# Row transfers of the last state-space quarter shared by two queues, and the mixing products spread out

## The diff under test

Four things are changed. The 16 row transfers of quarter 3 are split: SyncE issues 8 and GpSimd the other 8, counted on a semaphore of their own. GpSimd issues the weight of branch A (`Wpa`) behind them, where it was issued ahead. In the mixing stage the products of a head are placed between units of `ub` head 3, as banks come free, and the four y products and the sample's y product of quarter 0 come last; ScalarE's and VectorE's lists follow this order. In the early gates the chunk products 12 to 15 and the transposes 14 and 15 come one unit later, one half of a widening copy moves behind gate 0, and the transposes of `Bb` move from behind gate 19 to behind gate 18.

```diff
-G_CHUNK = {2: [8], 3: [9], 4: [10, 11], 9: [12], 10: [13], 11: [14, 15]}
-G_TURN = {0: [8], 1: [9], 2: [10], 3: [11], 7: [12], 8: [13], 9: [14], 10: [15]}
+G_CHUNK = {2: [8], 3: [9], 4: [10, 11], 10: [12, 13], 11: [14], 12: [15]}
+G_TURN = {0: [8], 1: [9], 2: [10], 3: [11], 7: [12], 8: [13], 10: [14], 11: [15]}
 G_WITHIN = {2: [4, 5], 3: [6, 7], 9: [8, 9], 10: [10, 11], 15: [12, 13, 14, 15]}
-G_WIDEN_C = {7: (2, 0), 8: (2, 1), 12: (3, 0), 13: (3, 1)}
+G_WIDEN_C = {0: (1, 1), 7: (2, 0), 8: (2, 1), 12: (3, 0), 13: (3, 1)}
...
+        ld_yp = sem("ld_yp")
...
-                    for jj in range(4):
+                    for jj in range(4 if qt < 3 else 2):
                         sp.dma_start(out=yT[32 * q4:32 * q4 + 32, qt, jj * 512:jj * 512 + 512],
                                      in_=yS[q4][32 * jj:32 * jj + 32, :]).then_inc(ld_y[qt], 16)
...
             load(Wglu, "w_glu", 0, ld_wglu)
+            g.wait_ge(pe_done, at("pe", "Y", 15))
+            for q4 in range(4):
+                g.wait_ge(act_done, at("act", "Y", 12 + q4))
+                for jj in (2, 3):
+                    g.dma_start(out=yT[32 * q4:32 * q4 + 32, 3, jj * 512:jj * 512 + 512],
+                                in_=yS[q4][32 * jj:32 * jj + 32, :]).then_inc(ld_yp, 16)
+            g.wait_ge(pe_done, at("pe", "Ys", 3))
+            g.wait_ge(ld_y[3], 128)
+            g.wait_ge(ld_yp, 128)
             g.wait_ge(act_done, at("act", "CAx", 3))
             load(Wpa, "w_pa", 0, ld_wpa)
-            g.wait_ge(pe_done, at("pe", "Ys", 3))
-            g.wait_ge(ld_y[3], 256)
             load(Wga[0], "w_in", 1536, ld_wga[0])
...
             tick(s5b, 2600)
+            v_sample()
             for h in range(2):
                 mix(h, 0)
                 mix(h, 1)
-            v_sample()
             mix(2, 0)
             mix(2, 1)
-            join()
-            tick(s5b, 1024)
             mix(3, 0)
...
-            for q in range(4):
+            for q in range(3):
                 t_out(q)
+            u_gate(3, 0, 4)
+            t_out(3)
+            u_gate(3, 1, 7)
+            widen_B(2, (1,))
+            for u in range(2, 5):
+                u_gate(3, u, 7 if u % 2 else 4)
             for q in range(4):
                 y_out(q)
             ys_out(0)
-            widen_B(2, (1,))
-            for u in range(5):
-                u_gate(3, u, 7 if u % 2 else 4)
-                if u == 0:
-                    widen_C(1, (0,))
-            widen_C(1, (1,))
+            widen_C(1, (0,))
...
             within(2)
+            mix_behind(1, 1)
+            heads(3, 0)
+            mix_behind(2, 0)
             within(3)
-            y_in(0)
-            mix_behind(1, 1)
-            for q in range(1, 4):
+            mix_behind(2, 1)
+            heads(3, 1)
+            mix_behind(3, 0)
+            heads(3, 2)
+            mix_behind(3, 1)
+            heads(3, 3, 4)
+            for q in range(4):
                 y_in(q)
             y_sample(0)
-            mix_behind(2, 0)
-            heads(3, 0)
-            mix_behind(2, 1)
-            heads(3, 1, 2, 3, 4)
-            mix_behind(3, 0)
-            mix_behind(3, 1)
...
+                if i == 18:
+                    t.wait_ge(act_done, at("act", "Y", 15))
+                    for qt in range(4):
+                        for r in range(2):
+                            j = t.transpose(PSH[4][:, (2 * qt + r) * 128:(2 * qt + r) * 128 + 128],
+                                            Bb[:, r, 4 * qt:4 * qt + 4, :].rearrange("p a b -> p (a b)"), identb)
+                    done(j, "BT")
```

More of the change, by code:

```diff
@@ L40 @@
 G_WIDEN_B = {5: (3, 0), 6: (3, 1)}
-G_WIDEN_C = {7: (2, 0), 8: (2, 1), 12: (3, 0), 13: (3, 1)}
[L43 to L46, removed]
+G_WIDEN_C = {0: (1, 1), 7: (2, 0), 8: (2, 1), 12: (3, 0), 13: (3, 1)}
+USE4 = [("LTo", q) for q in range(8)] + [("ub", 2, 1), ("ub", 2, 3), ("T", 1), ("ub", 3, 0), ("T", 3), ("ub", 3, 2), ("ub", 3, 4), ("Y", 1), ("Y", 3)]
+USE4 += [("LTo", 8), ("LTo", 9), ("LTo", 10), ("T", 5), ("LTo", 11), ("T", 7), ("Y", 5), ("Y", 7), ("LTo", 12), ("LTo", 13), ("T", 9),
+         ("LTo", 14), ("T", 11), ("LTo", 15), ("Y", 9), ("Y", 11), ("T", 13), ("T", 15), ("Y", 13), ("Y", 15)]
+USE7 = [("us",), ("ub", 2, 0), ("ub", 2, 2), ("ub", 2, 4), ("T", 0), ("T", 2), ("ub", 3, 1), ("ub", 3, 3), ("Y", 0), ("Y", 2), ("Ys", 0)]
 USE7 += [x for qt in range(1, 4) for x in (("T", 4 * qt), ("T", 4 * qt + 2), ("Y", 4 * qt), ("Y", 4 * qt + 2), ("Ys", qt))]
@@ L1109, in branches @@
                     for qt in range(4):
-                        v.wait_ge(ld_y[qt], 256)
+                        v.wait_ge(ld_y[qt], 256 if qt < 3 else 128)
+                    v.wait_ge(ld_yp, 128)
                 stt(merged[:, m, t0:t0 + n], other, 2.0, mgt[1][:, 0:n], ALU.mult, ALU.add)
@@ L1580, in _ @@
                     rho_out(2 if i == 5 else 3)
-            s.wait_ge(pe_done, at("pe", "BT"))
-            copy(BT.rearrange("p a b c -> p (a b c)"), PSH[4])
-            act.mark("BT")
+                if i == 18:
+                    s.wait_ge(pe_done, at("pe", "BT"))
+                    copy(BT.rearrange("p a b c -> p (a b c)"), PSH[4])
+                    act.mark("BT")
             i = 5 * NEARLY
@@ L1886, in _ @@
             for qt in range(4):
-                t.wait_ge(ld_y[qt], 256)
+                t.wait_ge(ld_y[qt], 256 if qt < 3 else 128)
+            t.wait_ge(ld_yp, 128)
             for u, (t0, n) in enumerate(UNITS):
```

## What the kernel has to compute

```python
z = x @ w_in + b_in
u_a, z_b, gate_a, gate_b = jnp.split(z, ...)
y_a, hT_re, hT_im = s5_mixer(u_a, h0_re, h0_im, ...)      # scan, y = Re(C h) + D u, gelu,
                                                          # then y * sigmoid(y @ w_glu + b_glu)
u_b, v_b = jnp.split(jax.nn.gelu(z_b), 2, axis=-1)
v_b = layer_norm(v_b, sgu_ln_g, sgu_ln_b)
y_b = u_b * spatial_mix(v_b, sgu_w, sgu_b)                # 4 heads, 128-position chunks
merged = (jax.nn.sigmoid(gate_a) * (y_a @ w_branch_a)
          + jax.nn.sigmoid(gate_b) * (y_b @ w_branch_b))
mix = merged @ w_out + b_out
x1 = layer_norm(DN_ALPHA * x + mix, ln1_g, ln1_b)
...                                                       # feed-forward part, second norm
```

## The kernel as it stood

| what | value |
|---|---|
| median of 3 runs | 1001.75 us (999.79 to 1165.44) |
| the profiled execution, its own time | 999.34 us |
| the profiled execution, span of its slowest core | 997.8 us |
| spans of the 8 cores | 993.9 to 997.8 us |
| granted TensorE clock, by core | 0.983 to 0.986 of full speed |
| busy: PE / DVE / ACT / POOL | 93% / 66% / 32% / 11% |
| chain that ended last: PE / DVE / issue / DMA / POOL / ACT | 76% / 9% / 5% / 3% / 3% / 3% |

### Its profile

The page is one execution under the profiler, slowest core; times in us unless marked ns, Lnnn a source line. Parts: engine busy times, 40 slices in busy tenths (PEclk is TensorE's granted clock), DMA queues, the critical chain, the costliest instruction groups (busy, mean ns, idle before and its releaser), DMA issues.

```text
span 997.8 us, 17262 instructions; the slowest of 8 cores (993.9 to 997.8 us)
## 1 busy us (share of the span) xinstructions
PE 929.5 (93%) x5341; PEld 484.9 (49%) x5426; DVE 658.0 (66%) x1080; ACT 318.9 (32%) x480; POOL 111.8 (11%) x193
## 2 busy tenths in 40 slices
PE   2998889897899999899999999999999999999996
PEld 1455455454454446544444444444444445775444
DVE  8699678872655667366754676744767864864577
ACT  4647674753422113333001342001331011542100
POOL 2017500002000210000200110100201100100003
PEclk9999999898999999899999999999999999999998
DMA  9955497443999993587243494233592333576202
GB/s 152 182 108 86 67 127 105 86 85 68 160 113 179 160 109 61 170 252 232 71 141 108 123 296 159 85 127 96 152 307 93 109 103 96 156 251 198 104 1 87
DMA packets 59517, 133.92 MB, mean 134 GB/s; under 512 B 8227, under 2 KB 17699, under 8 KB 57574
## 3 DMA queue, kind: packets, MB, share of 16 engines
q1 hardware_dynamic: 50982, 95.91, 30.8%
q0 software_dynamic: 8448, 36.91, 26.4%
HBM read 156.73 MB, written 27.64 MB: 185 GB/s over the span
## 4 chain that ended last, share of the span: by engine, by line
PE 76%; DVE 9%; issue 5%; DMA 3%; POOL 3%; ACT 3%; SPq 1%; DVEq 1%; POOLq 0%; ACTq 0%
PE psa L1637 50%; PE psb L1637 25%; DMA Wu<-w_in 2%; DVE k L651 1%; DVE strm L660 1%; DVE lst L676 1%; PE psa L1955 1%; DMA ring<-sc_w_up 1%; POOL vrs L552 1%; SPq L414 1%; POOL vrs L556 1%; DVE strm L651 1%; DVE merged L660 1%; DVE yT L660 1%; POOL vrs L554 1%
## 5 line engine op out<-in xcount | busy, mean ns | idle before, releaser
L1637 PE MATMUL psa<-x1T,ring 128*128 128x512 bf16 (+1 forms) x1264 | 226.4, 338 | 3.3 <-DVE x1T L664 0.9
L1637 PE MATMUL psb<-ring,hid 128*128 128x512 bf16 x876 | 199.6, 379 | 1.5 <-issue 0.3
L1637 PEld LDWEIGHTS psa<-x1T,ring 128*128 128x128 bf16 x1280 | 121.6, 98 | 107.6 <-issue 7.3
L651 DVE TENSOR_TENSOR hid<-rl 128x512 bf16<-128x512 f32 (+1 forms) x160 | 93.9, 587 | 82.1 <-ACT rl L1391 79.5
L1391 ACT ACTIVATE rl<-psa,cst 128x512 f32<-128x512 f32 (+1 forms) x160 | 96.7, 604 | 136.9 <-PE psa L1637 113.8
L1637 PEld LDWEIGHTS psb<-ring,hid 128*128 128x128 bf16 x896 | 86.4, 98 | 104.2 <-issue 2.8
L1391 ACT ACTIVATE pgt<-pgt 128x512 f32<-128x512 f32 (+1 forms) x34 | 21.4, 630 | 268.9 <-DVE pgt L651 268.9
L1391 ACT ACTIVATE sig<-psa,bhalf 128x512 f32<-128x512 f32 (+1 forms) x100 | 60.3, 604 | 136.6 <-PE psa L1637 129.8
L1637 PE MATMUL psa<-xJ,Wgb 128*128 128x512 bf16 (+1 forms) x310 | 63.5, 348 | 3.7 <-DVE vb L651 2.9
L660 DVE SCALAR_TENSOR_TENSOR mgt<-sig,psa 128x512 f32<-128x512 f32 (+1 forms) x60 | 35.0, 584 | 44.1 <-PE psa L1637 34.8
L1637 PE MATMUL psa<-xJ,Wga 128*128 128x512 bf16 (+1 forms) x315 | 61.5, 337 | 2.4 <-DVE yT L660 2.2
(11 more groups left out here) (217 smaller groups left out, 1162.2 us busy)
## 6 DMA issues: line engine op xcount, KB each, us to landing
ring<-sc_w_up SPq DMA_DIRECT2D x128, 256.0 KB, 4.5
ring<-sc_w_down SPq DMA_DIRECT2D x112, 256.0 KB, 3.7
sc_w_up<-w_up POOLq DMA_DIRECT2D x8, 1024.0 KB, 10.2
sc_w_down<-w_down POOLq DMA_DIRECT2D x16, 512.0 KB, 26.7
strm<-x_tok SPq DMA_DIRECT2D x16, 512.0 KB, 7.3
o_y<-strm SPq DMA_DIRECT2D x15, 512.0 KB, 5.8
wlast<-sc_w_down SPq DMA_DIRECT2D x16, 256.0 KB, 5.6
xJ<-xT POOLq DMA_DIRECT2D x3, 1024.0 KB, 25.8
```

The lines of the kernel that those rows point to most:

```text
L651: did(v.tensor_tensor(out=out, in0=a, in1=b, op=op).then_inc(dve_done, 1))
L1637: return t.matmul(out, lhsT=lhsT, rhs=rhs, start=start, stop=stop, **kw)
```

## Expected

TensorE was taken to bound the kernel. The terms, 4.0 (GLU) + 2.9 (mixing) - 0.7 - 0.7, summed to 5.5 us off, and the forecast was 995 us, range 988 to 1002.

## Measured

The edit cost 1.3% of the run time.

| what | before | after |
|---|---|---|
| median, us | 1003.07 (4 runs) | 1015.53 (4 runs, 1010.01 to 1016.14) |
| ratio to before | | 1.013 (95% interval 1.0112 to 1.0149) |
| span of the slowest core in the profile, us | 997.8 | 1013.3 |
| spans of the 8 cores, us | 993.9 to 997.8 | 1000.8 to 1013.3 |

A forecast was written before the change was run, and what follows sets the result against it.

The forecast's parts named there:

- The end of mixing: End of mixing: TensorE's 2.91 us wait for VectorE's eviction of head 3 was to go.
- the 2.91 us go: End of mixing: with y products last, TensorE has some 5 us of work during VectorE's eviction, so the 2.91 us wait goes.
- The 0.7 us: Near gates 0 and 1: one more widening copy on ScalarE gives back about 0.7 us.
- Gate 9: At gate 9: the 1.98 us idle time only changes its name, to ScalarE's copy, and costs up to 1 us more.
- The GLU: Ahead of the GLU: sharing quarter 3's transfers starts it near 239.7 us instead of 243.66, 4.0 us off the path.
- The branch weight: GpSimd's queue, ahead of gate weights: issued near 239.7 us, first gate weight lands near 256, wanted near 258, no wait.
- everything behind it passes the gain on: Behind the summed gains: everything is a chain of TensorE work that passes the 5.5 us on.
- The strongest way to no gain: Shared queue: first gate weight 25 us after 240, gates near 265 instead of 262.3, mixing gain eaten, 1002 us.

## Looking back

### Why the prediction was wrong

The prediction was 995 us, with a range to 1002; the kernel took 1015.53 us, 1.013 times the time before. (5.5 us off the 1001.75 us of before are 996.3 and not 995; that is not what made it wrong.)

**The main cause is a transfer, and the prediction did not look at it.** Its sum had no term for it, so it stood at nothing, without a reason. The mixing order puts the four y products of quarter 0 (the first four of 16 groups of the state-space mixer) last. They end some 8 us later, and so the 16 DMAs of 32 KB that SyncE issues to carry their result out of the four `yS` buffers start at 145.7 us and not at 137.4 us (core 0). There they run beside four casts of `w_up`, DMAs of 1 MB each that GpSimd issues one after the other; before, only the last of the 16 met the cast of 156.0 us, and none a later one. The last transfer lands at 184.6 us; before, it landed at 166.5 us. ScalarE needs the buffers for the next quarter near 170 us. It waited 15.75 us, and TensorE 14.5 us on that core, the slowest, and 4.7 to 12.0 us on the others. With the mixing order alone in the kernel before, the slowest of cores 4 to 7 took 1013.0 us instead of 1000.4. With the change whole and the last three casts held back until these transfers had landed, it took 999.4. The first shows that this part is sufficient for the loss, the second that the late start by itself costs nothing that shows, only where it meets the casts: in the second the transfers started no earlier, and the last was issued 17.6 us after the first instead of 29.4 us.

The Trainium skill, "DMA: Bandwidth & Descriptors", section "Issuing engines are not separate DMA queues", says that DMAs started by different engines run on the same 16 DMA engines and interleave. The trace agrees: SyncE's 32 KB transfer lands in 1.9 us in the median once GpSimd's casts are held, and in 7.5 us with the casts as they were. The same page, section "Queues, rings and completion order", says that each DMA engine takes turns between queues by packets; no run here shows the order of packets.

**The end of mixing** was said to gain 2.91 us, because TensorE gets work to fill its wait for VectorE. The wait did go, but on core 4 TensorE's waits from 118 to 162 us come to 5.0 us after and 4.8 us before: there are new ones of 1.3 us on VectorE between the heads, 0.8 us more on ScalarE, and 1.0 us on the gate weight, which lands only at 149.1 us. The first gate product began at 148.0 us as the mean of the eight cores, and before at 147.4. The whole package of mixing order and later chunk products (12 and 15 alone are later; 13 and 14 keep their units), with the casts held, measured nothing: 997.8 us with it, 997.13 us without. So the step "the 2.91 us go" was wrong in size, by all of it: a wait that is filled is not a gain where the next one stands close behind. The 0.7 us that the prediction gave back for one more widening copy of ScalarE did not show either: TensorE's waits on ScalarE's `LT` near gates 0 and 1 come to 0.8 us before and after.

**Gate 9** was said to change the name of its wait and to cost up to 1 us more. It did: 3.4 us on ScalarE's copy, after 1.98 and 0.32 us before, 1.1 us more on core 4.

**The GLU** (the products with `w_glu`, which read `yT`) was said to start 4.0 us earlier at equal arrival, as SyncE and GpSimd issue 8 of quarter 3's 16 transfers each. That was right: its wait for the transfers fell from 5.62 to 0.96 us, and with this part alone, and the branch weight left ahead, the GLU began 4.3 us earlier and the kernel ended 4.4 us earlier (ratio 0.9956). The transfers from GpSimd landed in 1.7 us in the median, where I had taken 3.

**The branch weight** (`Wpa`, now issued ahead of the gate weights) was said to bring no wait. On three of eight cores TensorE waited 4.1, 3.1 and 2.1 us for the first gate weight, which landed 18.2 us after the issue of the branch weight on core 0; the estimate was about 16. That wait stood in place of another, of 2.0 us for VectorE's `yT`: from the first GLU product to the first gate product core 0 took 19.0 us, and 18.8 before, and the other two 18.2 and 19.0 us, and 19.6 before. The price came later. In the kernel that has only the changed end of the gates, the branch weight behind the transfers gave back some 2.0 of the 3.9 us gained at the GLU, so the step "everything behind it passes the gain on" failed there. Between the first branch A product and the first output product TensorE waited 1.1, 1.7 and 2.2 us for VectorE's `mgt` on three of cores 4 to 7, and the stretch took 68.0 us as the mean of the four, against 66.1 us without such a wait in the kernel before and with the weight ahead. VectorE waited 7.2 to 12.4 us for rows of x on these cores, 0 to 6.3 us with the weight ahead, and 0 to 0.7 us in the kernel before. That the late rows of x are what makes `mgt` late was not tested by itself.

**The strongest way to no gain** that I named was a late first gate weight, at 1002 us. It was the right kind of event, transfers that meet in the shared engines, at the wrong place. The question that was not asked of the trace was what follows the y products in time: who reads their result, when the buffer must be free again, and how much room there was. The kernel before had 5.6 us of it on core 0: last issue at 156.2 us, 10.3 us to land beside a cast, first need at 172.1 us. The later start took 8.2 us, and the longer stretch of issues 10.6 us; the last landing was 0.7 us shorter. Together that is 18.1 us, against 5.6 us of room, and the need itself came 2 us earlier: the 14.5 us of the wait.

### What to carry to other kernels

When work is moved later because "it fills a gap", follow its result to the last reader before costing the gap: a store that frees a buffer has a deadline of its own. A run of bulk DMAs off the critical path can stretch every small transfer beside it (here from 1.9 us to as much as 10.2 us), so the slack that was enough in one place is no measure for a place 8 us later. Where such bulk work can wait, one semaphore can hold it until the small transfers have landed (here some 12 us came back with it, and no new wait showed), and the order within one engine's DMA queue is worth a look for each load that is put ahead of another.

### What the runs showed of the hardware

A small DMA beside bulk ones can cost its issuing engine too. SyncE's issue of a 32 KB transfer is 0.5 to 0.6 us long. Beside the casts six of the 16 issues of core 0 took 1.1 to 8.5 us, and the others stayed short; so the 16 are stretched by the queue that issues them and by the landing both. With the last three casts held, the nine issues of quarter 0 from 159.8 us on took 0.54 to 0.59 us each and landed in 1.8 to 1.9 us.

The long wait also cost TensorE its clock. Stretches of core 0 after the change (busy us of each engine, then the granted clock, DMA share, GB/s):

```profile
178.00:182.00 4.00, 0.00 (x0) 0.00 (x0) 0.00 (x0) 0.00 (x0) 0.00 (x0) 0.50 0.64 135
182.00:186.00 4.00, 0.58 (x2) 0.28 (x3) 0.00 (x0) 1.08 (x2) 0.00 (x0) 0.50 0.02 4
186.00:190.00 4.00, 4.00 (x32) 3.00 (x29) 0.00 (x0) 1.03 (x2) 0.00 (x0) 0.50 0.00 0
190.00:194.00 4.00, 3.67 (x14) 1.68 (x15) 0.00 (x0) 2.73 (x4) 0.00 (x0) 0.50 0.20 45
194.00:198.00 4.00, 4.00 (x23) 1.83 (x21) 2.46 (x3) 3.28 (x3) 0.00 (x0) 0.92 0.21 49
```

TensorE stood still from 170.9 to 185.4 us. The granted clock was 1.00 from 170 to 174 us, 0.52 from 174 to 178 us, and then 0.50, which is 1.2 of 2.4 GHz, for the rest of the idle time and for 8 us of work behind it. Four 512-column products took 1.22 us right after the wait, against 0.71 us for the same four before. The Trainium skill, "TensorE: Matmul & The Clock Gate", section "What's actually happening", says that the array is throttled by default and that activity releases it; the rows agree, with 0.50 after the idle time and 0.92 from 194 us on.
